# Decoder layer: causal masks as products added to the scores, later casts of the weights, and sums of the softmax without a stop in DRAM

## Chip, cores and metric
One program runs on all 8 cores of one Trainium2 chip. The metric is the device time of the slowest core in microseconds (us). Two cores share one of the four sequences of the batch.

## The reference, cut to what matters
The layer takes x of 4 x 8192 x 1024 and 256 memory tokens per sequence. After a LayerNorm one wide projection gives pool values u and gate pz, queries, keys and values of a differential attention with gate dz, memory queries mq with gate mz, and three merge gates g. The attention is the costly part:

```
sc = einsum(q, k) * scale                     # 8 heads, 2 maps each, 32 wide
bias = -slope[h] * (q_pos - k_pos)            # slope 2**-(h+1)
sc = where(q_pos >= k_pos, sc + bias, -inf)   # causal
p = softmax(sc); a = p[map 0] - lam * p[map 1]
att = rms_norm(a @ v) * (1 - lam_init)
```

Branch A is a causal mean over windows of 2, 4, 8 and 16 tokens, branch C attends to the memory tokens. Each branch is gated by SiLU, projected (y), weighted by a sigmoid gate and summed; an output projection (out), the residual and a second LayerNorm follow.

## The kernel before
**Tiling.** A sequence has 64 blocks of 128 tokens; the two cores of a sequence own 32 blocks each, four of every eight (PART: 0, 3, 4, 7 and 1, 2, 5, 6). A core computes queries and outputs of its own blocks only, and keys and values of all. It works in eight slots j; slot j brings 512 own and 512 other tokens, and its queries meet the keys of slots 0 to j. An attention step (Step) is one head, one slot of keys, one rank (`own` or `oth`) and up to two key tiles of 128; steps that the distance penalty makes negligible are left out. Slots 0 to 7 have 32, 61, 82, 100, 116, 130, 142 and 154 steps. A tile whose keys are of the slot of the queries is called `edge`; only there does the causal mask matter.

**One step.** TensorE multiplies keys by queries for two tiles and two maps, as four products of 32 rows, one in each row group of the array, into PSUM banks 0 to 3 (line 1217). For heads 0 to 2 (`EXACT` = 3) the distance penalty is added as 7-row products from the tables TK and TQ (line 1227); in edge tiles of the other rank one more set adds -30000 where a whole block lies ahead of the queries (line 1236). ScalarE takes the exponential of each tile (line 1448) into one of two buffers `pt`. In own edge tiles VectorE multiplies the 128 diagonal columns of both maps by a 0/1 triangle (line 1551); in edge tiles of the other rank of heads 3 to 7 it scales 128 columns by 0 or 1 (line 1554). The values' product (line 1258, four of them of full height) waits for that, and adds up in banks 4 and 5 over the head. Banks 0 to 3 are single, so the scores of a step wait for the exponentials of the step ahead of it.

**The end of a head pair.** Heads go in the order 1, 0, 3, 2, and so on. The first head's sums and values are copied to EA (line 1563), the second's to `er` and EA (lines 1570, 1572). SP writes the two rows of sums to DRAM (`suma`, `sumb`: sumd), reads them back as a 128x16 tile `esc` (E1, line 2087), VectorE takes reciprocals (line 1577), SP writes them to DRAM and reads them back spread over 128 partitions (lines 2094, 2100), and then VectorE forms the difference of the maps (lines 1585 on). The next pair's first copy to EA waits for that difference.

**Fill.** Everything else (transposes line 1300, projections, gates, y and out line 1183) is cut into groups that TensorE does between steps through banks 6 and 7: `lead` is work of slot j and preparation of slot j+1, `rest` is the gates, y and out of slot j-1 (the `tail`).

**What sets the order.** A planner on the host (class Plan) runs through the whole program once with fixed costs per operation. From its due times each engine gets one list, which it works off in order; semaphores guard every dependency. A list's order never changes on the chip, so a due time sets a place behind other work, not a time. SP's list holds all hardware DMAs, with their waits; GpSimd's holds its computations and the software DMAs, which alone can convert types.

**Weights.** They come as float32. GpSimd issues 18 casts, DRAM to DRAM, to bfloat16 copies (line 1820): each four blocks of 128x1024, or the matrix of v, or a half of the branch or output weights. SP then loads blocks from the copies, behind a wait for the cast's semaphore (line 1926). For what is needed earlier, `direct` keys, GpSimd loads the block itself and converts on the way (lines 1828, 1831): k, q, v, mq, u, dz, mz, pz of slot 0, the halo's u, and the memory's mk and mv.

Of the kernel before, what the change touches and what calls it, by code (L numbers as in the profile page):

```python
# [7 lines left out]
F32 = mybir.dt.float32  # L8
BF16 = mybir.dt.bfloat16
AF = mybir.ActivationFunctionType  # L10
ALU = mybir.AluOpType
# [17 lines left out]
NEG_BIG = -30000.0  # L29
# [239 lines left out]
def cast_order():  # L269
    out = [("v",)] + [cast_of((kind, 1, 0)) for kind in ("k", "q", "dz", "mq", "mz", "u", "pz")]  # L270
# [42 lines left out]
class Plan:  # L313


    def __init__(self):
# [26 lines left out]
        for i, c in enumerate(self.casts):  # L343
            self.cast_at[c] = CAST_FROM + CAST_GAP * i
            self.book("pool", self.cast_at[c], ("cast", c), 0.6)
# [59 lines left out]
    def ready(self, item):  # L405
# [253 lines left out]
    def step_cost(self, s):  # L659
        n = max(t.hi - t.lo for t in s.tiles) / 2400.0  # L660
        sc = 0.1 + n * (2 if s.h < EXACT else 1) + (n * 0.5 if s.h < EXACT and any(t.edge for t in s.tiles) else 0)
# [4 lines left out]
    def scores(self, s):  # L666
# [9 lines left out]
        for i, t in enumerate(s.tiles):  # L676
            if t.edge and not (t.st == "oth" and s.h < EXACT):
                ready = max(ready, self.book("dve", ends[i] + 0.18, ("M", s, i)) + 0.2)
# [17 lines left out]
    def ending(self, s):  # L696
# [17 lines left out]
        t = self.issue_dma(t, ("E1", j, hp), 2.3)  # L714
# [77 lines left out]
    def drain(self, which):  # L792
        while which or self.part_way:
            if self.urgent():
                continue
# [9 lines left out]
    def run(self):  # L805
# [79 lines left out]
        while self.rest or self.after or self.part_way:  # L885
            if self.urgent():
                continue
# [63 lines left out]
def build():  # L951
# [39 lines left out]
    sumd = nc.dram_tensor("sumd", [2, 1024], F32).ap()  # L991
# [123 lines left out]
    for n in ("gb", "const", "csmall", "csmall2", "mem", "sum", "sumc", "rec", "recb", "uhst0", "uhst1",  # L1115
# [39 lines left out]
    def tensor_program(e):  # L1155
# [41 lines left out]
        for item, part in PE:  # L1197
            kind = item[0]
            if kind == "S":
# [12 lines left out]
                small = s.h < EXACT  # L1212
                edge = [x for x in parts if small and x[0].edge and x[0].st == "oth"]
                for t, par, c in parts:
                    g = 2 * par + c
                    k0 = (256 if t.st == "own" else 0) + t.kt // 2 * 128
                    ins = e.matmul(ps[:, g * 512 + t.lo:g * 512 + t.hi], lhsT=kb[32 * g:32 * g + 32, k0:k0 + 128],  # L1217
                                   rhs=(QT if par == s.h % 2 else QX)[32 * g:32 * g + 32, s.h // 2, t.lo:t.hi],
                                   start=True, stop=not small,
                                   tile_position=(32 * g, 0))  # L1220
                    if not small and c:
                        ins.then_inc(pe, 1)
                        nPE.mark(("scores", s.no, par))
                if small:
                    for t, par, c in parts:
                        g = 2 * par + c
                        ins = e.matmul(ps[:, g * 512 + t.lo:g * 512 + t.hi], lhsT=TK[32 * g:32 * g + 7, s.h * 128:s.h * 128 + 128],
                                       rhs=TQ[32 * g:32 * g + 7, t.lo:t.hi], start=False, stop=not edge,
# [1017 lines left out]
```

## Time and profile before
| what | value |
|---|---|
| median of 3 runs | 2986.97 us (2985.37 to 3222.8) |
| profiled execution, its own time | 2974.96 us |
| its span, slowest core | 2973.4 us (cores 2950.5 to 2973.4) |
| TensorE, VectorE, ScalarE, GpSimd busy | 83%, 48%, 59%, 17% |
| DMA | 415.26 MB, mean 140 GB/s |
| mean granted clock, die 0 and 1 | 0.927, 0.932 |

Busy shares are means over stages that differ; the slices of the page and the tables of stretches show the stages. First exponentials of the slots are at 122, 432, 637, 898, 1206, 1558, 1956 and 2391 us, and the attention ends at 2846 us. TensorE's clock has two levels, 1.2 and 2.4 GHz; the rows give the mean granted clock of a stretch as a share of the full one.

### The profile page before, as it was taken

The numbers are of one execution on the slowest core, as the hardware profiler recorded it, in microseconds if no ns is written. First come the engines' busy times: TensorE is split into PE (matmuls) and PEld (weight loads), VectorE is DVE, ScalarE is ACT, GpSimd is POOL, SyncE is SP. The second block draws the span as 40 slices with busy tenths as digits, with TensorE's granted clock in tenths as the row PEclk, the third lists the DMA queues.
The fourth block names the chain that finished last, engine by engine and source line by source line (L and its number), as shares of the span: only waits on it lengthen the run. The fifth ranks groups of instructions, "written<-read, shape, count | busy, mean of one in ns | idle before, by whom it ended". The sixth has DMA issues, their size and how long they took to land.

```text
span 2973.4 us, 52637 instructions; the slowest of 8 cores (2950.5 to 2973.4 us)
## 1 busy us (share of the span) xinstructions
PE 2472.7 (83%) x14668; PEld 1049.4 (35%) x14668; DVE 1438.8 (48%) x2364; ACT 1759.9 (59%) x2099; POOL 509.0 (17%) x506
## 2 busy tenths in 40 slices
PE   4466668798798988888998888988899989899867
PEld 2122223343343433333333333333333334334323
DVE  5154616745626564555445554355553354443514
ACT  1123226666576766666776766767677757777721
POOL 3021301200201121113101121111121111112202
PEclk9766789999899999999999999999999999999969
DMA  9797984553454456434564346445444643543434
GB/s 201 130 141 130 162 184 132 157 145 92 141 141 118 118 158 172 131 102 139 168 174 118 104 139 188 124 128 144 139 142 126 183 134 99 162 132 100 130 119 140
DMA packets 439821, 415.26 MB, mean 140 GB/s; under 512 B 262368, under 2 KB 344928, under 8 KB 433696
## 3 DMA queue, kind: packets, MB, share of 16 engines
q1 hardware_dynamic: 431424, 379.35, 44.5%
q0 software_dynamic: 8128, 32.54, 8.3%
q8 instruction: 142, 2.33, 0.3%
q14 instruction: 127, 1.04, 0.1%
HBM read 367.26 MB, written 92.80 MB: 155 GB/s over the span
## 4 chain that ended last, share of the span: by engine, by line
PE 57%; DVE 12%; issue 9%; DMA 9%; ACT 6%; POOL 4%; SPq 2%; DVEq 0%; POOLq 0%; ACTq 0%
PE ps L1183 29%; PE ps L1258 17%; PE ps L1217 7%; ACT sb_pt L1448 6%; DMA sb_er<-recd 2%; POOL sb_mvr L1857 2%; DMA ktd<-sb_sto 1%; DMA vd<-sb_sto 1%; POOL sb_mvr L1853 1%; DVE sb_stt L1489 1%; PE ps L1280 1%; DVE sb_row L1640 1%; DVE sb_stt L1491 1%; DMA od<-sb_sto 1%; DMA sb_esc<-sumd 1%
## 5 line engine op out<-in xcount | busy, mean ns | idle before, releaser
L1448 ACT ACTIVATE sb_pt<-ps,sb_small 128x1024 bf16<-128x1024 f32 (+3 forms) x1604 | 1476.3, 971 | 554.9 <-PE ps L1217 417.5
L1258 PE MATMUL ps<-sb_pt,sb_vbuf 128*128 128x512 bf16 (+3 forms) x3208 | 761.4, 360 | 135.6 <-DVE sb_pt L1551 46.9
L1183 PE MATMUL ps<-sb_xT,sb_wr 128*128 128x512 bf16 x1792 | 483.3, 408 | 67.3 <-ACT sb_sto L1400 22.8
L1258 PEld LDWEIGHTS ps<-sb_pt,sb_vbuf 128*128 128x128 bf16 x3208 | 248.8, 99 | 500.0 <-issue 365.7
L1183 PE MATMUL ps<-sb_xTt,sb_wr 128*128 128x512 bf16 x1536 | 391.2, 385 | 13.0 <-DMA sb_wr<-wbf_cb 3.5
L1217 PE MATMUL ps<-sb_QX,sb_kbuf 32*128 32x512 bf16 (+3 forms) x1600 | 290.3, 358 | 66.5 <-ACT sb_pt L1448 56.1
L1217 PE MATMUL ps<-sb_QT,sb_kbuf 32*128 32x512 bf16 (+3 forms) x1608 | 290.5, 356 | 52.2 <-ACT sb_pt L1448 44.9
L1183 PEld LDWEIGHTS ps<-sb_xT,sb_wr 128*128 128x128 bf16 x1792 | 178.4, 103 | 292.9 <-issue 141.9
L1853 POOL TENSOR_SCALAR sb_mvr<-sb_mvr 128x1 f32<-128x1 f32 x100 | 60.8, 608 | 918.4 <-DVE sb_mvr L1494 881.6
L1183 PEld LDWEIGHTS ps<-sb_xTt,sb_wr 128*128 128x128 bf16 x1536 | 147.4, 99 | 188.2 <-issue 32.2
L1183 PE MATMUL ps<-sb_Ot,sb_wbr 128*128 128x512 bf16 x768 | 198.3, 383 | 4.1 <-DVE sb_fb L1691 1.5
L1777 DVE SCALAR_TENSOR_TENSOR sb_fb<-sb_fb,ps 128x512 f32<-128x512 f32 x192 | 131.4, 685 | 125.9 <-PE ps L1183 119.2
L1888 POOL TENSOR_TENSOR sb_fb<-sb_fb 128x512 f32<-128x512 f32 x64 | 82.2, 1285 | 630.1 <-DVE sb_fb L1777 630.1
L1455 ACT ACTIVATE sb_fb<-sb_fb 128x512 f32<-128x512 f32 x96 | 60.4, 630 | 214.4 <-DVE sb_fb L1670 205.2
L1769 DVE TENSOR_SCALAR sb_fb<-ps,sb_small 128x512 f32<-128x512 f32 x102 | 76.5, 750 | 198.9 <-PE ps L1183 198.6
L1217 PEld LDWEIGHTS ps<-sb_QX,sb_kbuf 32*128 32x128 bf16 x1600 | 80.7, 91 | 237.9 <-issue 236.2
L1217 PEld LDWEIGHTS ps<-sb_QT,sb_kbuf 32*128 32x128 bf16 x1608 | 80.7, 91 | 214.1 <-issue 212.5
L1897 POOL TENSOR_TENSOR sb_merged<-sb_fb 128x512 bf16<-128x512 f32 x64 | 82.3, 1286 | 351.3 <-DVE sb_fb L1777 299.7
L1551 DVE TENSOR_TENSOR sb_pt<-sb_pt,sb_maskb 128x256 bf16<-128x256 bf16 x256 | 79.4, 323 | 110.1 <-ACT sb_pt L1448 107.1
L1183 PE MATMUL ps<-sb_wv,sb_merged 128*128 128x512 bf16 x528 | 127.2, 380 | 4.9 <-POOL sb_merged L1897 3.1
L1400 ACT ACTIVATE sb_sto<-ps 128x512 bf16<-128x512 f32 x79 | 46.6, 598 | 139.1 <-PE ps L1183 65.1
L1670 DVE COPY sb_fb<-ps 128x512 f32<-128x512 f32 x96 | 65.9, 687 | 110.8 <-PE ps L1183 110.5
(122 smaller groups left out, 2565.0 us busy)
## 6 DMA issues: line engine op xcount, KB each, us to landing
sb_wr<-wbf_cb SPq DMA_DIRECT2D x388, 256.0 KB, 3.7
sb_kbuf<-ktd SPq DMA_DIRECT2D x218, 128.0 KB, 3.3
sb_vbuf<-vd SPq DMA_DIRECT2D x218, 128.0 KB, 3.5
sb_wbr<-wbf_br SPq DMA_DIRECT2D x64, 384.0 KB, 4.1
sb_row<-x_own SPq DMA_DIRECT2D x32, 512.0 KB, 5.3
sb_row<-x_oth SPq DMA_DIRECT2D x32, 512.0 KB, 5.1
hres<-sb_row SPq DMA_DIRECT2D x32, 512.0 KB, 3.1
sb_er<-recd SPq DMA_DIRECT2D x64, 256.0 KB, 4.7
```

The source lines that it names most:

```text
L1183: ins = e.matmul(bank(k, n), lhsT=pairs[i][0], rhs=pairs[i][1], start=(i == 0), stop=(i == len(pairs) - 1))
L1217: ins = e.matmul(ps[:, g * 512 + t.lo:g * 512 + t.hi], lhsT=kb[32 * g:32 * g + 32, k0:k0 + 128], rhs=(QT if par == s.h % 2 else QX)[32 * g ...
L1258: ins = e.matmul(ps[:, (4 + c) * 512 + t.lo:(4 + c) * 512 + t.hi], lhsT=vb[:, kv, :], rhs=pt[:, t.kt % 2, c * 512 + t.lo:c * 512 + t.hi], ...
L1448: e.activation(out=pt[:, par, :].rearrange("p (c q) -> p c q", c=2)[:, :, t.lo:t.hi], in_=ps[:, 2 * par * 512:(2 * par + 2) * 512].rearran ...
L1455: e.activation(out=fb[FB[("zt",) + item[1:]]][:, :], in_=fb[FB[("zx",) + item[1:]]][:, :], func=AF.Tanh, scale=0.5).then_inc(act, 1)
L1551: e.tensor_tensor(out=part, in0=part, in1=maskb[:, :].unsqueeze(1).to_broadcast([128, 2, 128]), op=ALU.mult).then_inc(dve, 1)
L1670: e.tensor_copy(out=fb[FB[key]][:, :], in_=psum(item)).then_inc(dve, 1)
L1769: e.tensor_scalar(out=fb[FB[item]][:, :], in0=psum(item), scalar1=bg[:, n * 8 + dt_:n * 8 + dt_ + 1], scalar2=None, op0=ALU.add).then_inc( ...
L1777: e.scalar_tensor_tensor(out=t[:, :], in0=t[:, :], scalar=1.0, in1=psum(item), op0=ALU.add, op1=ALU.mult).then_inc(dve, 1)
L1853: e.tensor_scalar(out=mv[:, 2:3], in0=mv[:, 1:2], scalar1=LN_EPS if key[0] == "ln" else 4.0 * LN_EPS, scalar2=None, op0=ALU.add).then_inc( ...
L1888: e.tensor_tensor(out=m0[:, :], in0=m0[:, :], in1=m1[:, :], op=ALU.add).then_inc(pool, 1)
L1897: e.tensor_tensor(out=merged[:, dt_, :], in0=m0[:, :], in1=m2[:, :], op=ALU.add).then_inc(pool, 1)
```

## The change
**Casts and direct loads.** The casts' due times are written out one by one. The first five are now the blocks of u, dz, mq, mz and pz (70 to 130), then v, k, q (160 to 190); the other ten (gates, branch, output) lie at 300 to 520. Only mk, mv, and slot 0's k, v and q stay direct, 12 blocks and two matrices; the other 24 blocks go by cast and SP. Direct loads are planned longer ahead.

**Masks.** The scores of a step are made in four stages: keys, distance (heads 0 to 2), ahead (edge tiles of the other rank, now all heads, 128 columns of the block alone), diagonal (own edge tiles, all heads: a 128x128 table of 0 and -30000 times the identity, onto 128 columns). VectorE's two operations and the values' wait for them are gone.

**Sums.** `suma` and `sumb` write from one partition straight into the halves of `esc`; E1 and sumd are gone. `suma` waits for the write of the previous pair's reciprocals.

**Planner.** Its costs follow, and while it waits for a head pair's end it may place fill.

```diff
-CAST_FROM, CAST_GAP, CAST_LANDS = 45.0, 13.0, 22.0
+CAST_AT = (70.0, 85.0, 100.0, 115.0, 130.0, 160.0, 175.0, 190.0, 300.0, 320.0, 345.0, 370.0, 395.0, 420.0, 445.0, 470.0, 495.0,
+           520.0)
+CAST_LANDS = 24.0
 def direct(key):
-    return key[0] in ("mk", "mv", "uh") or (key[0] in ("k", "v", "q", "mq", "u") and key[1] == 0) \
-        or (key[0] in ("dz", "mz", "pz") and key[1] == 0)
+    return key[0] in ("mk", "mv") or (key[0] in ("k", "v", "q") and key[1] == 0)
...
-    out = [("v",)] + [cast_of((kind, 1, 0)) for kind in ("k", "q", "dz", "mq", "mz", "u", "pz")]
+    out = [cast_of((kind, 1, 0)) for kind in ("u", "dz", "mq", "mz", "pz")] + [("v",)] + [cast_of((kind, 1, 0)) for kind in ("k", "q")]
...
-            if not direct(key[1]):
+            if direct(key[1]):
+                at = max(at, self.soonest(key[0]) + 2.0 * LANDS[key[0]] + 2.0)
+            else:
                 at = max(at, self.cast_at[cast_of(key[1])] + CAST_LANDS + LANDS[key[0]])
...
             while any(a[1] == "chain" for a in self.after):
-                if not self.urgent():
+                if not self.urgent() and not self.fill():
                     self.t += 0.1
...
+                ahead = max(ahead, 26.0) if ring != "row" and direct(key) else ahead
...
+                stage = {t: ["keys"] + ["distance"] * (s.h < EXACT) + ["ahead" if t.st == "oth" else "diagonal"] * t.edge
+                         for t in s.tiles}
+                for what in ("keys", "distance", "ahead", "diagonal"):
                     for t, par, c in parts:
...
+                        elif what == "ahead":
+                            k0 = (EXACT + t.kt) * 128
+                            ins = e.matmul(ps[:, g * 512 + q0:g * 512 + q0 + 128], lhsT=TK[rows, k0:k0 + 128],
+                                           rhs=TQ[rows, q0:q0 + 128], start=False, stop=True, tile_position=(32 * g, 0))
+                        else:
+                            ins = e.matmul(ps[:, g * 512 + q0:g * 512 + q0 + 128], lhsT=maskb[:, :], rhs=ident[:, :],
+                                           start=False, stop=True)
...
-                if masked:
-                    e.wait_ge(dve, nDVE["mask", s.no, masked[-1].kt % 2])
...
                 if key != (0, 0):
-                    e.wait_ge(S["sumc"], N["sumc"][(key[0], key[1] - 1) if key[1] else (key[0] - 1, 3)])
-                e.dma_start(out=sumd[1:2, :], in_=EA[0:1, :, :].rearrange("p c q -> p (c q)")).then_inc(S["sum"], 16)
+                    e.wait_ge(S["rec"], N["rec"][(key[0], key[1] - 1) if key[1] else (key[0] - 1, 3)])
+                e.dma_start(out=esc[64:128, :], in_=EA[0:1, :, :].rearrange("p c (a b) -> p (c a) b", b=16)).then_inc(S["sum"], 16)
...
-                e.dma_start(out=esc[:, :], in_=sumd.rearrange("g (a b) -> (g a) b", b=16)).then_inc(S["sumc"], 16)
...
-    mask = (kk <= qq).astype(f)
+    mask = np.where(qq > kk, NEG_BIG, 0.0).astype(f)
```

## Rows read from the trace of the kernel before
**Rows 1.** The page: busy us and share; tenths busy in 40 slices.
```profile
PE 2472.7 (83%) x14668; PEld 1049.4 (35%) x14668; DVE 1438.8 (48%) x2364; ACT 1759.9 (59%) x2099; POOL 509.0 (17%) x506
PE   4466668798798988888998888988899989899867
...
DMA  9797984553454456434564346445444643543434
```

**Rows 2.** Stretches: length; busy PE, PEld, DVE, ACT, POOL; clock, DMA share, GB/s.
```profile
51.00:121.00 70.00, 33.09 (x139) 13.79 (x137) 7.44 (x9) 10.07 (x17) 9.59 (x15) 0.73 0.98 142
121.00:431.00 310.00, 185.58 (x982) 84.72 (x984) 132.78 (x240) 78.77 (x116) 59.96 (x76) 0.71 0.84 151
431.00:637.00 206.00, 173.90 (x1175) 79.54 (x1168) 119.37 (x215) 128.36 (x167) 31.59 (x30) 0.93 0.53 149
...
1206.00:2846.00 1640.00, 1482.00 (x8796) 611.65 (x8793) 799.33 (x1273) 1143.24 (x1314) 271.61 (x248) 0.97 0.47 134
```

**Rows 3.** The chain of waits, before 200 us: start, us, what.
```profile
51.16 42.61 DMA ktd<-sb_sto
...
94.57 22.15 DMA vd<-sb_sto
...
176.43 17.00 DMA sb_esc<-sumd
```

**Rows 4.** DMA queues in 121 to 431 us: packets, MB, share of 16 engines.
```profile
q0 software_dynamic: 4304, 22.28, 54.7%
q1 hardware_dynamic: 24601, 24.21, 29.4%
```

**Rows 5.** Line 1820: landings of the casts.
```profile
DMA to landing us min/median/max: 9.4/16.7/42.6
```

**Rows 6.** GpSimd in order of time: direct load of v, first, third, fourth and last casts.
```profile
43.10 0.62 POOL L1831 DMA_DIRECT2D sb_wv<-w_v  x1
...
53.41 0.61 POOL L1820 DMA_DIRECT2D wbf_v<-w_v  x1
...
72.09 0.99 POOL L1820 DMA_DIRECT2D wbf_cb<-w_cb  x2
...
371.82 1.08 POOL L1820 DMA_DIRECT2D wbf_out<-w_out  x2
```

**Rows 7.** Waits: us, times, longest; the last row is of 0 to 450 us.
```profile
ACT sb_pt L1448 <- PE ps L1217: 417.5, 418, 10.6
...
PE ps L1258 <- DVE sb_pt L1551: 46.9, 21, 9.2
...
PE ps L1258 <- DVE sb_pt L1554: 24.6, 14, 9.0
...
PE ps L1258 <- DVE sb_pt L1551: 18.5, 4, 9.2
```

**Rows 8.** Groups of VectorE's masks: busy us, mean ns, idle before.
```profile
L1551 DVE TENSOR_TENSOR sb_pt<-sb_pt,sb_maskb 128x256 bf16<-128x256 bf16 x256 | 79.4, 323 | 110.1 <-ACT sb_pt L1448 107.1
...
L1554 DVE TENSOR_SCALAR sb_pt<-sb_pt,sb_small 128x256 bf16<-128x256 bf16 x160 | 49.0, 321 | 107.4 <-ACT sb_pt L1448 105.5
```

**Rows 9.** Groups of 7-row products by form; one run of eight transposes, by time.
```profile
L1236 PE MATMUL ps<-sb_TQ,sb_TK 7*128 7x384 bf16 x76 | 8.5, 351 | 0.0
...
L1236 PE MATMUL ps<-sb_TQ,sb_TK 7*128 7x128 bf16 x48 | 5.5, 225 | 0.0
...
2089.62 0.61 PE L1300 MATMUL ps<-sb_ident,sb_xn 128*128 128x128 bf16 x8
```

**Rows 10.** TensorE in order of time: one step's scores, then four value products.
```profile
1257.05 0.39 PE L1217 MATMUL ps<-sb_QX,sb_kbuf 32*128 32x512 bf16 x2
...
1257.38 1.04 PE L1258 MATMUL ps<-sb_pt,sb_vbuf 128*128 128x512 bf16 x4
```

**Rows 11.** Waits for the read of sums; VectorE at the last head pair.
```profile
DVE sb_esc L1577 <- DMA sb_esc<-sumd: 35.3, 14, 15.6
...
2851.31 0.25 DVE L1577 RECIPROCAL sb_esc<-sb_esc 128x16 f32<-128x16 f32 x1 [2.34 <-DMA sb_esc<-sumd]
```

More of the change, by code:

```diff
@@ L342, in __init__ @@
         self.cast_at = {}
-        for i, c in enumerate(self.casts):
-            self.cast_at[c] = CAST_FROM + CAST_GAP * i
-            self.book("pool", self.cast_at[c], ("cast", c), 0.6)
+        for c, t in zip(self.casts, CAST_AT):
+            self.cast_at[c] = t
+            self.book("pool", t, ("cast", c), 0.6)
         self.run()
@@ L660, in step_cost @@
         n = max(t.hi - t.lo for t in s.tiles) / 2400.0
-        sc = 0.1 + n * (2 if s.h < EXACT else 1) + (n * 0.5 if s.h < EXACT and any(t.edge for t in s.tiles) else 0)
+        sc = 0.1 + n * (2 if s.h < EXACT else 1) + sum({"oth": 0.03, "own": 0.16}[t.st] for t in s.tiles if t.edge)
         va = 0.1 + sum(2 * (t.hi - t.lo) / 2400.0 for t in s.tiles)
@@ L675, in scores @@
         ready = end + 0.18
-        for i, t in enumerate(s.tiles):
-            if t.edge and not (t.st == "oth" and s.h < EXACT):
-                ready = max(ready, self.book("dve", ends[i] + 0.18, ("M", s, i)) + 0.2)
         self.done["exp", s.no] = end + 0.18
@@ L793, in drain @@
         while which or self.part_way:
+            assert self.t < 5000.0, (which[:3], self.part_way)
             if self.urgent():
@@ L885, in run @@
         while self.rest or self.after or self.part_way:
+            assert self.t < 5000.0, (self.rest[:3], self.after)
             if self.urgent():
@@ L1114, in build @@
         N["cast", c] = Tally(16)
-    for n in ("gb", "const", "csmall", "csmall2", "mem", "sum", "sumc", "rec", "recb", "uhst0", "uhst1",
+    for n in ("gb", "const", "csmall", "csmall2", "mem", "sum", "rec", "recb", "uhst0", "uhst1",
               "uhst2", "uhst3", "uhs", "xst", "xt", "ot", "qdup0", "qdup1", "qdup2", "qdup3"):
@@ L1211, in tensor_program @@
                 free(*[2 * par + c for _, par, c in parts])
[L1212 to L1223, printed above, removed]
@@ L1231, in tensor_program @@
                             ins.then_inc(pe, 1)
                             nPE.mark(("scores", s.no, par))
-                for t, par, c in edge:
-                    g = 2 * par + c
-                    k0 = (EXACT + t.kt) * 128
-                    ins = e.matmul(ps[:, g * 512 + t.lo:g * 512 + t.hi], lhsT=TK[32 * g:32 * g + 7, k0:k0 + 128],
-                                   rhs=TQ[32 * g:32 * g + 7, t.lo:t.hi], start=False, stop=True, tile_position=(32 * g, 0))
-                    if c:
-                        ins.then_inc(pe, 1)
-                        nPE.mark(("scores", s.no, par))
@@ L1248, in tensor_program @@
                 e.wait_ge(act, nACT["exp", s.no, s.tiles[-1].kt % 2])
-                masked = [t for t in s.tiles if t.edge and (t.st == "own" or s.h >= EXACT)]
-                if masked:
-                    e.wait_ge(dve, nDVE["mask", s.no, masked[-1].kt % 2])
                 vb, pt = vbufs[par0][vk], PTs[s.no % 2]
@@ L1540, in vector_program @@
                 lam()
-            elif kind == "M":
-                _, s, i = item
-                pt = PTs[s.no % 2]
-                for t in s.tiles[i:i + 1]:
-                    par, b0 = t.kt % 2, t.kt * 128
-                    part = pt[:, par, :].rearrange("p (c q) -> p c q", c=2)[:, :, b0:b0 + 128]
-                    if not t.edge or (t.st == "oth" and s.h < EXACT):
-                        continue
-                    e.wait_ge(act, nACT["exp", s.no, par])
-                    if t.st == "own":
-                        e.tensor_tensor(out=part, in0=part, in1=maskb[:, :].unsqueeze(1).to_broadcast([128, 2, 128]),
-                                        op=ALU.mult).then_inc(dve, 1)
-                    else:
-                        e.tensor_scalar(out=part, in0=part, scalar1=okm[:, t.kt:t.kt + 1], scalar2=None,
-                                        op0=ALU.mult).then_inc(dve, 1)
-                    nDVE.mark(("mask", s.no, par))
             elif kind == "E0a":
```

31 lines of the change are left out of this document (16 added, 15 removed).

## The prediction
> **What bounds the kernel now.** The page's busy line gives TensorE 83% of the span, ScalarE 59%, VectorE 48% [rows 1]. The strip of slices says where the missing share lies: in the first six or seven of 40 slices (74 us each) TensorE is at 4 to 6 tenths, the DMA engines at 7 to 9; from the eighth slice on TensorE is at 8 to 9 tenths and DMA at 4 to 5. So there are two kernels to judge: a start that waits for transfers, and a long steady part that TensorE bounds.
>
> The table of stretches [rows 2] cuts at the first exponentials of slots 0, 1 and 2 (121, 431 and 637 us). TensorE's work at full clock is busy time times granted clock: slot 0 does 185.58 x 0.71 = 132 us of it in 310 us, a rate of 0.425; slot 1 does 162 in 206 (0.785); slots 4 to 7 do 1437 in 1640 (0.88). The DMA share is 0.84 in slot 0 and 0.53 in slot 1.
>
> The chain of waits [rows 3] names what slot 0 waits for. A store of 64 KB of keys holds the chain for 42.6 us, a store of values for 22.2, and 8 KB of sums that are read back for 17.0. The queue rows of the stretch [rows 4] say what is in their way: the software queue, GpSimd's, is 54.7% of the DMA engines' time for 22.28 MB. That is 170 us, 7.6 us per MB; the hardware queue moved 24.21 MB for 29.4%, 91 us, 3.8 us per MB. On that queue stand the 18 casts of weights from float32 to bfloat16 (about 1.05 MB written each) and the direct loads of single blocks. Casts were issued between 53 and 373 us, the last ones just before slot 1 began [rows 6].
>
> In the steady part the two waits this change is about are small: TensorE sat idle 46.9 us for VectorE's masks of own blocks and 24.6 us for those of the other rank's; 18.5 us of that lies before 450 us [rows 7].
>
> **The change part by part.** My sums are made against the profiled execution (2974.96 us), which is 12.0 us under the median of the runs, 2986.97. I take the difference from the sum and put it on the median.
>
> *The start of the attention.* Between 43 and 74 us GpSimd issues the direct loads of v and mv (2.1 MB), six of single blocks (1.6) and, between the first two rows of casts, four casts (4.2) [rows 6]: 2.1 + 1.6 + 4.2 = 7.9 MB, and the stall that the chain shows from 51.2 to 116.7 us is the time these take. After the change none of the four casts is due before 70 us. Two (u, dz) are by 85, so of 7.9 MB between 3.7 and 5.8 stand ahead of the last stored values: 66 us become 31 to 48. I take 40, a gain of 26: the attention starts at 95. The longer lead that direct loads get in the plan falls on blocks that wait for transposes anyway; I cost it at nothing, and at 5 us if that cover is gone.
>
> *Slot 0.* The 20 blocks of mq, u, dz, mz, pz and the 4 of the halo are no longer read as float32 by GpSimd but as bfloat16 by SP. 24 blocks are 6.3 MB: 48 us of DMA engine time at 7.6 us per MB become 24 at 3.8. Each adds an issue on SP (0.3 to 0.5 us, 24 of them, 10 us in all), which hides where SP has nothing due; behind a wait for a cast, every store behind it waits too. Eight casts stand at 70 to 190, then none until 300. Until about 205 I leave slot 0 at its old rate: 110 us x 0.425 = 47 us of the 132. The other 85 run without a software queue. Ends: 0.425 as before, 0.785 as slot 1. Slot 0 has 32 short steps and serial ends of head pairs, so I take 0.6, the middle: 142 us. It ends at 347 instead of 431, a gain of 84 (the 26 included).
>
> *Slot 1.* The other ten casts now lie at 300 to 520, under slot 1, that is 80 us of DMA time in some 220, a share of 0.36 upon 0.53. If the rate fell by the slope between slots 1 and 0 (0.36 for a share of 0.547), it would be 0.55 and slot 1 would last 295 us, 89 more. If only that part of the slope is the casts' which I took for slot 0 (0.6 to 0.425), the rate is 0.67 and slot 1 lasts 241, 35 more. I take 35: net 49. A second way to the same number: from 51 to 637 us the DMA engines work 69 + 260 + 109 = 438 us; less 24 that is 414. At slot 0's share of 0.84 this lasts 493 us, a gain of 93; at the old mean of 0.75, 553 us, a gain of 33; at the middle, 0.79, 62. The start gives between 49 and 62; I take **58**, bounds 0 and 93.
>
> *The masks.* Removed are 256 products and 160 scalings on VectorE, 128 us of its time [rows 8]. It is no bound, but TensorE's waits for them go: 71.5 less 18.5 in the start is 53 us. Behind a mask stands the exponential it masks, 0.3 us earlier at the least (one mask's time), and where the long waits (9 us) are, VectorE was itself stuck behind something else; I count two thirds, 35. Added for the other rank's blocks are 7-row products on 128 columns in 80 steps of heads 3 to 7. Four row tiles run side by side, so a set lengthens a step by one product's distance of 0.056 us (below), 5 us in all. In the 48 steps of heads 0 to 2 the same products shrink to 128 columns from up to 512; the commonest form, 384, lasts 351 ns and the smallest 225 [rows 9], at most 0.126 us a step, and a quarter have 128 already: 4 us less. Added for own blocks are 4 full 128x128 products in each of 128 steps. The nearest row is that of transposes [rows 9]: eight of them, each with its own weights, in 0.61 us; with 0.22 for one product's passage that is 0.056 us apart. 128 x 4 x 0.056 = 29 us. TensorE is busy 0.90 of the steady part, so I count it whole. Net: -35 + 5 - 4 + 29 = **-5**, bounds -52 (all 53 us of waits go, and idle time hides the 29) and +44 (no wait less, and the 43 of the next paragraph).
>
> A full-height product behind four row tiles costs more than its columns: the values' first product starts 0.33 us after the scores' first, where the values' own products of as many columns are (1.04 - 0.39) / 3 = 0.22 us apart [rows 10]. Before, this turn came after the scores; now it comes ahead of the diagonal product, and the exponential waits for it: 0.11 + 0.22 us later in each own step. The Trainium skill (TensorEngine Tiling (Array Packing), Key Properties) says a change of tiling mode drains the engine. By that rule the turn is only moved, as each own step had one already, and the sum stays; if each step paid it twice it would be 43 us instead of 29. The row shows the turn, and no row shows whether it is paid again.
>
> *The sums.* The ends of 32 head pairs lose one transfer: sums go into the 128x16 tile directly, not by DRAM. Its price shows at the last pair: VectorE sat idle 2.34 us until the read had landed, with nothing beside it [rows 11]. VectorE waited 35.3 us for that read in 14 of the 32, the longest 15.6 [rows 11]; that one is in slot 0, counted already. The bounds are 0 and the other 20. I take 2 at the end and 5 elsewhere. SP loses an issue with its two waits. The wait moved to the first store (for the previous pair's reciprocals to be out) is long met, since its own wait, the first head's accumulator, comes after the previous difference. VectorE at 48% instead of 44% also empties PSUM a little late; 4 us for that, bounds 0 and 10.
>
> Sum: -58 - 5 - 7 - 4 = **-74 us**: 2901 against the profiled time, **2913** against the median.
>
> **The rivals.** *(A) The stall is moved, not removed.* What speaks for it: casts cost 7.6 us per MB wherever they stand, and slot 1 at 0.53 + 0.36 would be as full as slot 0 was. The chain shows small transfers that suffer whenever the software queue is full. The Trainium skill (DMA: Bandwidth & Descriptors, Queues, rings and completion order) has each DMA engine take turns between queue rows, a packet at a time. By that, a waiting store pays for casts in slot 1 as in slot 0; the stores of the chain [rows 3] agree. Against: slot 1's loads are issued well ahead, and its chain of sums lies beside twice the steps. Time: slot 1 pays the 89 us of the slope, the start nets +5, the rest -16: 2976. *(B) A transfer in SP's queue waits for its cast,* the slower side. SP issues in order; a load of a gate block stands behind a wait for its cast, and stores, keys and values stand behind it. The plan allows 24 us from a cast's due time; the casts' median landing is 17 us and the longest 42.6 [rows 5]. From a landing of 24 us on SP is held. If six of the ten needed in slot 1 land at 42.6, SP stands 6 x 18.6 = 112 us: -74 + 112 = +38, 3025. Against it: such waits are absent now, and 42.6 is a time with directs beside. *(C) The diagonal products cost 0.55 us a step* (0.33 for the turn and 0.22), because the exponential is what the step waits for: ScalarE waits 417.5 us for scores already [rows 7]. 70 us instead of 29: 2954. *(D) The start is nearly clean:* DMA at 0.84 throughout, gain 93, and all 53 us of mask waits: -93 - 23 - 11 = -127, 2860. *(E) The plan places the loads no earlier* than GpSimd did, and the casts, which stand in GpSimd's order behind its other work, slip as they do now (266 due, 373 issued): about 2975.
>
> **How the numbers follow.** Forecast 0.45, own range 2885 to 2940; A 0.18; B 0.10; C 0.09; D 0.15; E 0.03. A measurement here tells 2% from no change, that is 2927 and 3047. Of the forecast's 0.45 some 0.37 is under 2927, with D 0.52 faster. Slower than 3047 needs more of B than I priced, or A with the masks at their bound; I leave it 0.07. The rest, 0.41, is within 2%. The range 2855 to 2985 holds the forecast, two thirds of D, most of A, and C and E: 0.8.
>
> **What would show it.** The first scores near 95 us instead of 121. First exponential of slot 1: near 347 (A: about the same, B too); of slot 2: near 580 (A 630, B later). Software queue empty between about 205 and 300. SP waits for casts in slot 1: none by my sum; over 50 us means B. No waits of TensorE for masks; ScalarE's wait for the diagonal line under 40 us in total (C: over 60). Distance between the diagonal products 56 ns; over 100 would break the sum of the masks. VectorE's busy time down by 128 us. It is wrong as a whole if slot 2 starts after 620, or if slots 2 to 7 take more than 10 us longer than their 2209 us (637 to 2846).

## The result and the profile after
The change makes the kernel faster: the ratio to the kernel before is 0.9737, 95% interval 0.9695 to 0.9779. The median of its four executions is 3024.8 us, outside my range of 2855 to 2985, and the median of before in the same set is 3079.09; in both sets half of the executions have a die at a lower granted clock (0.80 to 0.81 in the change's) and are longer, for which my forecast had no term, and the ratios and the times given below leave such executions out. What is left is 2905.49 and 2909.97 us (the profiled one) against a forecast of 2913. The total is near the forecast; its parts are not. The ratio rests on two executions of each kernel, so its interval is 66 to 91 us of some 2985, and every difference below that is taken against the change by ratios carries these 12 us either way; in plain times such differences come out some 5 us smaller.

The page of after: busy us and share of the span, then DMA's tenths in 40 slices.
```profile
PE 2472.8 (85%) x15500; PEld 1074.9 (37%) x15500; DVE 1345.5 (46%) x1994; ACT 1749.8 (60%) x2080; POOL 506.9 (17%) x482
...
DMA  9775476764454456544564446444554564453444
```
Against [rows 1] TensorE is as long busy in a span 67 us shorter, VectorE 93 us less, and the DMA strip is down in slices 3 to 6.

The table of stretches of after, columns as in [rows 2], cut at the first exponentials of slots 0, 1, 2 and 3, and of slots 4 to 7:
```profile
51.00:110.00 59.00, 29.50 (x150) 13.70 (x148) 7.43 (x9) 10.46 (x17) 8.56 (x13) 0.77 0.91 153
110.00:370.00 260.00, 176.02 (x1084) 85.79 (x1081) 122.80 (x192) 79.03 (x115) 43.10 (x44) 0.81 0.58 143
370.00:601.00 231.00, 181.15 (x1265) 83.84 (x1264) 109.85 (x168) 124.74 (x162) 37.56 (x37) 0.88 0.71 168
601.00:870.00 269.00, 227.71 (x1530) 100.47 (x1529) 123.13 (x185) 169.54 (x209) 42.42 (x38) 0.91 0.53 134
1178.00:2780.00 1602.00, 1482.50 (x9242) 625.26 (x9236) 748.36 (x1091) 1141.08 (x1310) 277.52 (x249) 0.98 0.49 138
```
Slot 0 is 50 us shorter than in [rows 2], its DMA share 0.58 instead of 0.84. Slot 1 is 25 us longer at 0.71 instead of 0.53, slot 2 is 8 longer, and slots 4 to 7 are 38 shorter at a slightly higher clock. This is the slowest core, core 1; its slots 4 to 7 take 1600 us, those of the other seven 1592 to 1593, so that the medians of the next section show 46.

The DMA queues of after (packets, MB, share), first in slot 0, then in slot 1:
```profile
q1 hardware_dynamic: 28726, 30.52, 41.8%
q0 software_dynamic: 432, 6.55, 16.3%
...
q1 hardware_dynamic: 35553, 30.16, 46.7%
q0 software_dynamic: 368, 8.39, 24.3%
```
In slot 0 the software queue takes 42 us instead of 170 [rows 4]; its price is 6.5 us per MB, the hardware queue's 3.6. The chain of waits of after (start, us, what) still has a store in front of the attention:
```profile
83.75 22.97 DMA vd<-sb_sto
```
and GpSimd in order of time shows why, and when the last cast goes out:
```profile
72.01 1.02 POOL L1802 DMA_DIRECT2D wbf_cb<-w_cb  x2
...
681.36 0.61 POOL L1802 DMA_DIRECT2D wbf_out<-w_out  x1
```
The casts due at 70 and 85 both leave at 72, since nothing of GpSimd's list stands between them; the one due at 300 leaves at 391, the one due at 520 at 681. SP's queue waited for a cast once (us, times, longest), which ends rival B:
```profile
SPq L1907 <- DMA wbf_cb<-w_cb: 1.0, 1, 1.0
```
One of the forecast's signs came out on the side of rival C, ScalarE's wait for the diagonal line, which I wanted under 40 us and C over 60:
```profile
ACT sb_pt L1446 <- PE ps L1237: 106.5, 82, 10.2
```
The sign was badly chosen. The last product ahead of an exponential gets the whole wait for the step, so most of these waits stood on the keys' line before. ScalarE's four waits for scores (lines 1226, 1230, 1234 and 1237) are 540 us together, against 551 in the kernel before; what the diagonals cost has to come from the runs below.

### The profile page after: what moved, and what is told of

Read it like the earlier page. It is cut to its first block, busy times and chain, and to the rows that moved or that the text cites. A ratio compares the mean times of both kernels' runs of the same rounds, so it can differ in the third digit from the quotient of the medians.

```text
span 2906.9 us, 53241 instructions; the slowest of 8 cores (2889.6 to 2906.9 us)
## 1 busy us (share of the span) xinstructions
PE 2472.8 (85%) x15500; PEld 1074.9 (37%) x15500; DVE 1345.5 (46%) x1994; ACT 1749.8 (60%) x2080; POOL 506.9 (17%) x482
## 4 chain that ended last, share of the span: by engine, by line
PE 63%; DVE 11%; issue 8%; DMA 6%; ACT 5%; POOL 5%; SPq 2%; DVEq 0%; POOLq 0%; ACTq 0%
PE ps L1185 32%; PE ps L1256 18%; PE ps L1226 7%; ACT sb_pt L1446 5%; POOL sb_mvr L1835 2%; POOL sb_mvr L1839 1%; DMA sb_er<-recd 1%; PE ps L1278 1%; PE ps L1237 1%; DVE sb_row L1622 1%; DMA sb_esc<-sb_er 1%; DVE sb_stt L1487 1%; DVE sb_stt L1489 1%; PE ps L1269 1%; DMA vd<-sb_sto 1%
## 5 line engine op out<-in xcount | busy, mean ns | idle before, releaser
L1256 PE MATMUL ps<-sb_pt,sb_vbuf 128*128 128x512 bf16 (+3 forms) x3208 | 754.3, 357 | 74.4 <-DVE sb_ea L1545 44.1
L1185 PE MATMUL ps<-sb_xT,sb_wr 128*128 128x512 bf16 x1792 | 466.5, 396 | 38.4 <-DVE sb_fb L1652 13.5
L1835 POOL TENSOR_SCALAR sb_mvr<-sb_mvr 128x1 f32<-128x1 f32 x100 | 76.5, 765 | 836.0 <-DVE sb_mvr L1492 817.4
L1751 DVE TENSOR_SCALAR sb_fb<-ps,sb_small 128x512 f32<-128x512 f32 x123 | 92.3, 750 | 259.3 <-PE ps L1185 259.3
L1453 ACT ACTIVATE sb_fb<-sb_fb 128x512 f32<-128x512 f32 x96 | 60.4, 630 | 199.0 <-DVE sb_fb L1652 198.6
L1478 ACT ACTIVATE sb_fb<-sb_fb 128x512 f32<-128x512 f32 x123 | 77.5, 630 | 100.6 <-DVE sb_fb L1751 97.7
L1185 PEld LDWEIGHTS ps<-sb_Ot,sb_wbr 128*128 128x128 bf16 x768 | 74.2, 99 | 94.3 <-issue 13.6
```

The lines of the kernel that those rows point to most:

```text
L1185: ins = e.matmul(bank(k, n), lhsT=pairs[i][0], rhs=pairs[i][1], start=(i == 0), stop=(i == len(pairs) - 1))
L1256: ins = e.matmul(ps[:, (4 + c) * 512 + t.lo:(4 + c) * 512 + t.hi], lhsT=vb[:, kv, :], rhs=pt[:, t.kt % 2, c * 512 + t.lo:c * 512 + t.hi], ...
L1453: e.activation(out=fb[FB[("zt",) + item[1:]]][:, :], in_=fb[FB[("zx",) + item[1:]]][:, :], func=AF.Tanh, scale=0.5).then_inc(act, 1)
L1478: e.activation(out=t[:, :], in_=t[:, :], func=AF.Tanh, scale=0.5).then_inc(act, 1)
L1751: e.tensor_scalar(out=fb[FB[item]][:, :], in0=psum(item), scalar1=bg[:, n * 8 + dt_:n * 8 + dt_ + 1], scalar2=None, op0=ALU.add).then_inc( ...
L1835: e.tensor_scalar(out=mv[:, 2:3], in0=mv[:, 1:2], scalar1=LN_EPS if key[0] == "ln" else 4.0 * LN_EPS, scalar2=None, op0=ALU.add).then_inc( ...
```

## A budget of the time
For the experiments I use one table. In each profiled execution the stretch is cut at first exponentials; each entry is the median of the eight cores (for sums by DRAM, of cores 4 to 7). Idle is the time of slots 4 to 7 in which no product ran on TensorE, low the time of that stretch whose granted clock was the lower level; duration less idle less half of low is the work at full clock.

| kernel | slot 0 | slots 1-3 | slots 4-7 | idle | low | work |
|---|---|---|---|---|---|---|
| before | 302 | 767 | 1639 | 158 | 91 | 1436 |
| masks, old order | 299 | 756 | 1627 | 140 | 81 | 1447 |
| no masks, old order | 295 | 755 | 1619 | 143 | 89 | 1432 |
| sums, old order | 302 | 763 | 1636 | 157 | 90 | 1434 |
| casts alone | 263 | 813 | 1646 | 161 | 106 | 1432 |
| masks, own plan | 320 | 755 | 1632 | 142 | 88 | 1446 |
| sums, own plan | 313 | 790 | 1631 | 156 | 96 | 1427 |
| masks and sums | 329 | 770 | 1605 | 122 | 86 | 1440 |
| casts and masks | 249 | 803 | 1642 | 148 | 99 | 1445 |
| **after** | 258 | 808 | 1593 | 115 | 52 | 1452 |
| after, sums by DRAM | 260 | 818 | 1599 | 120 | 51 | 1454 |
| after, VectorE masks | 261 | 817 | 1601 | 140 | 46 | 1438 |
| after, casts under slot 0 | 289 | 791 | 1604 | 122 | 77 | 1444 |
| after, diagonals twice | 259 | 805 | 1601 | 113 | 45 | 1466 |
| after, other order 1 | 257 | 808 | 1603 | 122 | 80 | 1441 |
| after, other order 2 | 257 | 804 | 1596 | 117 | 50 | 1454 |
| after, first casts later | 267 | 805 | 1592 | 115 | 46 | 1454 |
| same, loads of mk and mv late | 267 | 810 | 1589 | 114 | 44 | 1453 |
| before, other order 1 | 297 | 777 | 1640 | 163 | 82 | 1436 |
| before, other order 2 | 297 | 780 | 1643 | 161 | 101 | 1432 |

The change's 46 us in slots 4 to 7 are 43 us less idle and 20 less for the clock, against 16 more work. Only the idle figure is firm: kernels that have the change's operations in other orders have 1441 to 1454 of work, less where low is large, so that halving low takes off too much. Differences of under some 10 us between clock and work show nothing by themselves.

## Experiments: one part alone
**Masks and sums in the order of before.** The plan is untouched, so every list keeps its order; only what is issued changes.
```diff
             elif kind == "M":
-                (wait for the exponential, product or scaling of its 128 columns)
+                continue
 # and the four stages of scores; or, for the second run, the old scores without any product in the masks' place
```


> The kernel before with the masks of the change alone: ahead and diagonal products, no VectorE masks, no wait of the values for them; the plan and so the order of every engine's list are those of before. The change gained 66 us, 36 of it before slot 2 and 30 in slots 2 to 7. Theory 1 (the 30 us are the masks): 20 to 35 us faster, all of it after slot 0, distance between diagonal products 56 ns. Theory 2 (my prediction: waits gone and products added about cancel): 0 to 10 us faster. Theory 3 (the 30 us come from the sums or from the new order of the lists): within 5 us of before.

> The kernel before without VectorE's masks and without products in their place (own diagonals, and the other rank's blocks of heads 3 to 7, stay unmasked); the plan is that of before. It is the most that dropping VectorE's masks can give. Theory 1: 50 to 65 us faster, so that the products of the run above cost about 30. Theory 2: 35 us faster. Theory 3: under 10 us faster, the masks' waits being replaced by waits for exponentials.

Measured: 0.9924 (0.9893 to 0.9954), 23 us of some 2985, and 0.9877 (0.9817 to 0.9937), 37 us; the second kernel leaves the causal mask of these blocks out, and only bounds what can be had. So the waits that go are worth 37 us in all, about the 35 that I counted, and the products cost 14. Both intervals together leave this 14 some 20 us either way; the run with the diagonals twice, below, gives 14 to 19. For the masks theory 1 holds (3 us of the 23 lie in slot 0), for the bound theory 2; my own price of the products, 29 + 5 - 4, was about double. Rival C's 70 us for them lies outside.

> The kernel before with only the sums written straight into the 128x16 tile, one transfer less in each of 32 head pairs; plan and order of before. Theory 1 (prediction): 7 us faster, 2 of it at the end, with more in slot 0 where the read back took 17 us: up to 20. Rival (the chain of sums stands beside other work except at the end): 2 us faster, slot 0 within 3 us of before.

```diff
-                e.dma_start(out=sumd[1:2, :], in_=EA[0:1, :, :] ...
+                e.dma_start(out=esc[64:128, :], in_=EA[0:1, :, :] ...
             elif kind == "E1":
-                (wait for both sums, read sumd into esc)
+                continue
```
Measured: 0.9978 (0.9956 to 1.0), 7 us, the forecast, with no gain at the interval's edge, and in slots 1 to 7, not in slot 0, which stays at 302: there the rival was right.

**Casts alone.** The new due times, order and `direct`, all else as before.

> The kernel before with the casts' due times, their order and the direct loads of the change; masks and sums as before. Theory 1: it has the whole of the start's gain: attention at 110 us, slot 1 at about 370, slot 2 at about 600, 36 us faster there and 30 to 45 us faster at the end. Rival (the sums without their stop in DRAM shorten slot 0, whose ends of head pairs are on the path): slot 1 not before 385, under 25 us faster at the end.

Measured: 1.0004 (0.9987 to 1.002). Neither theory as a whole: the start's gain is there (slot 1 begins at 371 us, slot 2 at 607), without any help of the sums, and is gone at the end. That is what rival A of the prediction said, for the casts without the rest. Stretches of this kernel, slots 1 and 4 to 7, columns as above:
```profile
371.00:607.00 236.00, 178.96 (x1164) 80.53 (x1162) 119.41 (x215) 128.18 (x166) 37.12 (x38) 0.88 0.75 170
...
1191.00:2840.00 1649.00, 1488.33 (x8796) 612.02 (x8794) 798.54 (x1273) 1146.53 (x1315) 271.39 (x248) 0.97 0.47 134
```
It is given back as 28 us in slot 1, under the casts, 18 in slots 2 and 3 together (767 to 813 in the table less the 28) and 7 in slots 4 to 7.

The three parts alone add to 30 us; the change is 78 (0.0263 x 2985), 66 at the least. Some 48 are missing.

## Experiments: parts together
```diff
 # masks with their costs in the plan; sums with a chain one transfer shorter and fill in the wait for it
-        for i, t in enumerate(s.tiles): ... ready = max(ready, self.book("dve", ends[i] + 0.18, ("M", s, i)) + 0.2)
-        t = self.issue_dma(t, ("E1", j, hp), 2.3)
-                if not self.urgent():
+                if not self.urgent() and not self.fill():
```


> Masks of the change with the plan's costs for them (no place for VectorE's masks, a longer scores step, values due right after the exponential); casts and sums as before. With the old order the masks gave 0.9924. Theory 1: the new order gives as much again, 0.982 to 0.987. Theory 2: within 0.002 of the run with the old order, 0.990 to 0.994.

> Sums of the change with the plan's chain one transfer shorter and the fill while a head pair's end is awaited; casts and masks as before. With the old order the sums gave 0.9978. Theory 1: 0.990 to 0.995, gained at slots 0 and 1 and at the first head pairs of each slot, where the plan let TensorE's time pass. Theory 2: within 0.002 of the run with the old order.

> The whole change except its first part: masks and sums of the change, with the plan's costs that belong to them and the fill at the end of a head pair, but casts and direct loads as before. The parts alone (masks 23 us, sums 7, casts 0, with the old order for the first two) add to 30 us, and the change gained 78; some 48 us belong to the lists' new order or to a pair of parts. Theory 1 (masks and sums pay once the plan knows of them; the casts give nothing at the end, as alone): ratio to before 0.970 to 0.980, slots 4 to 7 shorter by 40 us or more. Theory 2 (the casts' gain of 30 us at the start is kept only if the steady part has room, which masks and sums make): 0.984 to 0.988, so that the change is 25 us faster than this.

> Casts and masks of the change with the plan's costs, and the fill; the sums still stop in DRAM. Against the change it lacks the shorter chain alone. Theory 1 (casts give nothing at the end): as the masks alone with their plan, within 0.004. Theory 2 (casts pay where the masks make room): 0.976 to 0.981, and the sums are worth 7 us or less in the change.

Measured: masks with their plan 0.9983 (0.9959 to 1.0007), worse than in the old order; sums with their plan 1.0063 (1.0039 to 1.0087), slower than before; both together, old casts, 0.9969 (0.9933 to 1.0005); casts and masks without the sums 0.9892 (0.9849 to 0.9936). Theory 1 falls in each, since the plan is no free gain, and no theory 2 meets its figure.

The table says where it goes. Under the old casts slot 0 gets longer with the new plans, 302 to 320, 313 and 329 us. TensorE's wait behind a store, in the kernel with masks and sums and in the kernel before (us, times, longest):
```profile
PE ps L1179 <- ACT sb_sto L1392: 59.6, 6, 27.3
```
```profile
PE ps L1183 <- ACT sb_sto L1400: 46.7, 5, 19.1
```
And slot 0 of the kernel with masks and sums in order of time, VectorE, then TensorE:
```profile
279.41 0.25 DVE L1555 RECIPROCAL sb_esc<-sb_esc 128x16 f32<-128x16 f32 x1 [33.95 <-DMA sb_esc<-sb_er]
...
279.95 0.69 DVE L1669 COPY sb_fb<-ps 128x512 f32<-128x512 f32 x1
```
```profile
280.89 3.57 PE L1179 MATMUL ps<-sb_xT,sb_wr 128*128 128x512 bf16 x8 [32.97 <-DVE sb_fb L1669]
```
VectorE stands 34 us for a single transfer of sums, the copy that gives TensorE its bank back comes behind that in VectorE's list, and TensorE stands 33 us with it. Before, the longest wait for sums is 15.6 us [rows 11]. So these plans put other work of VectorE behind the chain of sums, where they expect it sooner, and under the old casts it comes late; that the casts are what makes it late is the comparison with the change, not this row. Under the new casts the same masks and sums leave slot 0 at 258. So the casts are worth nothing alone and 69 us on top of masks and sums (0.9969 to 0.9737). Theory 2 has the sign of this and a third of the size: 16 us come ahead of the attention (first exponential at 125 and 109), 71 in slot 0, 38 are given back in slots 1 to 3, and 12 more come in slots 4 to 7: 61 of the 69, as far as two profiled executions show it. Slots 4 to 7 needed experiments that leave the order of the change alone.

## Experiments: the order of the change kept
```diff
 # sums by DRAM: at the place of the second store of sums, after it
+                e.wait_ge(S["sum"], N["sum"][("b",) + key])
+                e.dma_start(out=esc[:, :], in_=sumd.rearrange("g (a b) -> (g a) b", b=16)).then_inc(S["sumc"], 16)
 # VectorE masks: put into its list at their due time, with no place booked for them
+                self.add("dve", ends[i] + 0.18, ("M", s, i))
 # diagonals twice: the product issued twice
 # casts under slot 0 (this one's order is its own)
-300.0, 320.0, 345.0, 370.0, 395.0, 420.0, 445.0, 470.0, 495.0, 520.0
+203.0, 216.0, 229.0, 242.0, 255.0, 268.0, 281.0, 294.0, 307.0, 320.0
```


> The change with its own plan and lists, but the sums go by DRAM again: the write, the wait and the read back stand where the second store of sums stood. With another order (casts and masks of the change, sums before) the change was 46 us faster than the kernel with the stop; alone, with the order of before, the sums gave 7 us. Theory 1 (the lists' order makes the 46 us): 5 to 15 us slower than the change, ratio to before 0.976 to 0.979. Theory 2 (the transfer itself sits on TensorE's path when the rest is fast): 35 us or more slower, 0.985 and up.

> The change with its own plan and lists, but VectorE masks again (own diagonals, and the other rank's blocks of heads 3 to 7), each at the due time that it would have in VectorE's list, and no products for them. Theory 1 (a mask is worth what it is in the order of before): 20 to 30 us slower than the change, 0.981 to 0.984. Theory 2 (the order, not the masks, carries the gain): within 10 us of the change, under 0.977.

> The change with each diagonal product made twice (the penalty is then -60000), 512 products of 128x128 more, same plan and lists. The prediction priced 512 of them at 29 us, 0.056 us each. Theory 1: 15 to 29 us slower than the change. Theory 2 (idle time of TensorE hides them): under 8 us. Rival C (a step waits for its turn in full): 40 us or more; the turn is there once already, so it would show here only if the distance between the products is over 100 ns.

> The change with its ten later casts due at 203 to 320, every 13 us, instead of 300 to 520; all else and the first eight as in the change. Theory 1 (a cast costs where it stands: rival A of the prediction): slot 0 longer by 20 to 30 us, slot 1 shorter by as much, and the end within 10 us of the change. Theory 2 (slot 0, with serial head pairs, pays more for a cast than slot 1 does): the start of slot 2 later by 20 us or more and the end by as much, 0.980 and up.

Measured: **sums by DRAM** 0.9841 (0.9813 to 0.987), 31 us slower than the change, between the theories and near the second. On core 7 VectorE waits 103.1 us for the sums (98.6 to 107.7 on cores 4 to 7), against 60 to 71 on the cores of the change and 35.3 in [rows 11] (us, times, longest):
```profile
DVE sb_esc L1560 <- DMA sb_esc<-sumd: 103.1, 27, 17.5
```
The same transfer costs four times its 7 us in the order of before. That the plan does not know of it is one reading; two others are not separated from it. The read back now stands right behind its store, so that SP's queue stands for that store (59.1 us in 32 waits on core 7, against 27.4 in 19 in the kernel before). And the surroundings are new: casts and masks without the sums, whose plan knows of the transfer, is 46 us behind the change. Of the loss the profiled execution shows 12 us in slots 0 to 3 (260 and 818 against 258 and 808) and 6 in slots 4 to 7; it is 13 us short of the ratio, within the ratios' intervals.

**VectorE masks** 0.9825 (0.9806 to 0.9844), 26 us slower than the change: theory 1. The masks are worth 23 us in the order of before and 26 in the change's, or 21 in plain times (2927.5 to 2932.37 us against 2905.49 and 2909.97): a result that carries over. In slots 4 to 7 idle rises from 115 to 140 and work falls by 14.

**Diagonals twice:** no ratio with an interval is on record; two executions took 2919.93 and 2923.39 us, the five of before in that set 2976.82 to 2986.39 with 2981.0 in the middle. That is 0.980, about 19 us above the change by the ratio and 14 in plain times, at the lower edge of theory 1. Work in slots 4 to 7 rises by 12 to 14 us (1466 against 1452 to 1454 where low is as small), as 256 products at 0.056 us should, and their duration by 8. Idle time covers only 2 us of it; where the rest went is not shown. The change in order of time, at an own step:
```profile
1510.70 0.39 PE L1226 MATMUL ps<-sb_QT,sb_kbuf 32*128 32x512 bf16 x2
...
1511.02 0.40 PE L1237 MATMUL ps<-sb_ident,sb_maskb 128*128 128x128 bf16 x4
1511.26 0.49 PE L1256 MATMUL ps<-sb_pt,sb_vbuf 128*128 128x256 bf16 x4
```
The four diagonal products take (1511.26 - 1511.02) / 4 = 0.06 us each, and the values follow them at that distance. Behind the four row tiles the first full product comes after 0.32 us, as the values did in [rows 10]. The turn is only moved ahead of the diagonals, not paid twice. The Trainium skill (TensorEngine Tiling (Array Packing), Key Properties) says that a change of tiling mode drains the engine; the row agrees, with one such turn. So rival C's price is not there.

**Casts under slot 0** 0.982 (0.9802 to 0.9838), 25 us slower than the change: theory 2. Slot 0 is 31 us longer, slots 1 to 3 are 17 shorter, slots 4 to 7 11 longer. These 11 are no more than another order makes (next section); the 14 in slots 0 to 3 are, since there other orders move a kernel by 8 us at most. Its chain has, beside seven casts issued from 264 to 334 us,
```profile
334.73 38.30 DMA od<-sb_sto
```
So the ten casts cost more in slot 0 than in slots 1 and 2; that TensorE has more other work there is my explanation, not a measurement.

## Experiments: is it luck?
```diff
 # one figure of the plan each: landing of the second store of sums, or the bound on fill ahead
-2.3
+2.4  (after), 2.2 (before)
-AHEAD_MAX 3.0
+AHEAD_MAX 2.9  (after, and before)
```


> The change, with one figure of the plan changed: the landing of the second store of sums is planned at 2.4 us instead of 2.3. No operation is added or left out; only the lists' order changes. In slots 4 to 7 the change is 46 us faster than before, and kernels with parts of it but other orders are 3 slower to 34 faster. Theory 1 (the order is a lottery of 10 to 25 us, part of the 46 us is luck): this one is 10 to 30 us slower than the change, ratio to before 0.977 to 0.984. Theory 2 (the gain of slots 4 to 7 is what masks and sums do together): 0.972 to 0.976.

> The change, with the plan's bound on how far fill may run ahead at 2.9 us instead of 3.0; only the lists' order changes, and less than in the run above. Theory 1: within 15 us of the change, 0.972 to 0.979. Theory 2: 0.972 to 0.976.

> The kernel before, with the landing of the second store of sums planned at 2.2 us instead of 2.3; only the order changes. Theory 1 (lottery): the ratio to before may be anything from 0.992 to 1.008, with slots 4 to 7 changed by more than 8 us. Theory 2: within 0.002 of 1.

> The kernel before, with the plan's bound on fill ahead at 2.9 us instead of 3.0; only the order changes. Theory 1: 0.992 to 1.008. Theory 2: within 0.002 of 1.

Measured: the change in other orders 0.9805 (0.9757 to 0.9853) and 0.9755 (0.972 to 0.9789); the kernel before in others 1.0052 (1.0023 to 1.0082) and 1.0037 (1.0019 to 1.0054). The order alone moves a kernel by 5 to 20 us (the 20 is 13 in plain times), so theory 2 in its narrow form falls; but slots 4 to 7 stay in two groups, 1639 to 1643 and 1593 to 1603, against theory 1's condition for the kernels of before. Luck makes some 10 of the 46 us there, not all. The ten kernels at 1589 to 1605 us (two of them follow) are just those whose plan has both the masks' and the sums' costs of the change, and the fill at a head pair's end (no run has the costs without the fill), whether or not the operations are as planned (VectorE masks 1601, sums by DRAM 1599). All with only one of the two in the plan stand at 1631 to 1642. What differs among the lists of these two groups I haven't found; only that it shows as idle time (with products as masks 113 to 122 against 140 to 148; with VectorE's masks 140 against 156 to 163) and in seven of the ten as a low clock of 44 to 52 us instead of 77 to 106.

## Experiments: the start
```diff
-CAST_AT = (70.0, 85.0, 100.0, 115.0, 130.0, 160.0, ...
+CAST_AT = (90.0, 100.0, 110.0, 120.0, 135.0, 160.0, ...
 # second run, as well: mk and mv keep their old lead
+... if ring != "row" and direct(key) and key[0] not in ("mk", "mv") else ahead
```


> The change with its first five casts due at 90, 100, 110, 120, 135 instead of 70 to 130, so that GpSimd issues the first two only behind its work for the halo's rows and not at 72 us. In the change a store of values waits from 83.8 to 106.7 us. Theory 1 (a store lands when the software queue has run dry, 7.6 us per MB: 2.1 MB less ahead of it are 16 us): the first exponential near 95 us instead of 110, the end 5 to 15 us earlier than the change, 0.969 to 0.972. Rival (the loads of mv and mk, 2.1 MB issued between 66 and 73 us, already hold the store): the first exponential not before 104, no gain at the end.

> The kernel above, and the direct loads of mv and mk get their old, shorter lead (14 and 22 us instead of 26). Theory 1: as above or 5 us earlier at the first exponential. Rival: the first exponential near 95 only here, since only here both the casts and mv are out of the store's way.

Measured: the first exponential at 90.9 and 90.2 us, against 110.3 in the change. The first run's chain and GpSimd:
```profile
74.36 12.54 DMA vd<-sb_sto
```
```profile
114.48 0.61 POOL L1802 DMA_DIRECT2D wbf_cb<-w_cb  x1
```
Theory 1 holds for the start: with two casts less on the software queue, 2.1 MB, the store goes out at 74.4 us instead of 83.8 and lands after 12.54 us instead of 22.97. The loads of mv and mk made no further difference; in the second run they went out at the same time, so their part isn't shown. The ratios are 0.9728 (0.9663 to 0.9793) and 0.9721 (0.9684 to 0.9758), the times 2894.6, 2895.06 and 2906.7 us, and 2895.1 to 2897.95. Of 19 us at the start, slot 0 loses 9 again (258 to 267) and slot 1 12 (232 to 244), and slot 2 gains 12 (269 to 257); what is left at its end is about 10. The last two need not be the casts': the change in other order 1, with its casts where they were, has 246 and 256 in these slots. Both beat before, but their intervals overlap the change's; that the second beats the change is likely (2895 to 2898 us against 2905 and 2910) and not shown.

## Why the prediction was right and wrong
- **The start of the attention: wrong by half.** 26 us forecast, 12 measured. I had 3.7 to 5.8 of 7.9 MB ahead of the last store, reading due times as times. In GpSimd's list nothing stood between 85 and the halo's rows, so both casts left at 72. At 5.8 MB my own sum still gives 18 us; for the other 6 no run has the cause. Moved behind that work, the casts gave 91 us, where I had said 95.
- **Slot 0: near.** 252 us forecast (95 to 347), 260 measured. The rate at full clock is 176.02 x 0.81 / 260 = 0.55, where I had composed 0.425 and 0.6, a mean of 0.52.
- **Slot 1: near. Slot 2: missed.** 35 us longer forecast, 25 measured, at a rate of 0.69 (0.67 forecast). But I ended the casts at 520; all ten slipped, the rival E of my list, to 391 to 681, and slot 2 lost 8 to 11 us. The start's net gain at slot 3's first exponential is 28 us on the slowest core (898 to 870) and 19 by the medians, not 58. Rival A's mechanism is at work: part of the casts' cost is moved with them, so that the gain is smaller than I forecast, though only with the casts alone down to nothing.
- **Masks: the term was mis-sized.** 5 us forecast, 23 to 26 measured. The waits were right (35 against 37). The products, counted at 29 whole because TensorE is busy 0.90, cost 14 to 19. Each of them takes the 0.056 us that I gave it, so counting them whole is the step that failed; that idle time hides the rest is not shown, as it shrinks by 2 or 3 us only. VectorE is freed by 93 us, not 128, partly since 21 more gate tiles, 16 us, fell to it (L1751 x123 against L1769 x102 before, 0.75 us each).
- **Sums and relief: 7 us right alone, wrong in the whole.** In the change's order the same transfer is worth 31 us. I priced an operation by who waits for it now, and did not ask who would wait for it in the new order.
- **What I had no term for:** the order. This is the step that failed most: I took a new plan to cost and give nothing. The plan with both changes takes some 25 to 35 us from slots 4 to 7, and it needs the new casts, or slot 0 pays 27 for it. That ten kernels fall into line by their plan is shown; what in the lists does it is open. The total met the forecast by luck: two misses, 30 us or more too much at the start and as much too little in the steady part, cancel. That the median lies outside my range has the reason given with the result.

## What to carry to other kernels
Where a host planner writes the order, price three things apart: the operation, the plan's belief in it, and the two together; a part tried alone with its own plan may show nothing (casts) or a loss (sums) and still carry the whole. A due time is a place in a queue: read from the trace what stands between two neighbours. And before trusting 0.5%, change a figure of the plan that has no meaning and see how far the time moves.

## What the runs showed of the hardware
Small stores on the hardware queue, whose medians over the kernel before are 1.8 to 3.3 us, land later the more the software queue has in flight: after 42.6 us with 7.9 MB issued around it (the store of keys at 51 us), after 23.0 with two casts fewer (values at 84 us), after 12.5 with two fewer again (values at 74 us), and after 38.3 behind the last casts of the kernel with casts under slot 0. The software queue, which carries mostly casts from DRAM to DRAM, costs 6.5 to 7.6 us of all 16 engines per MB, the hardware queue's loads and stores 3.6 to 3.8. By the Trainium skill (DMA: Bandwidth & Descriptors, Queues, rings and completion order) an engine takes turns between queue rows at each packet; these stores agree with it as far as they share the engines, and no run here shows the turns. In the step shown, full 128x128 products between four row tiles and the values come 0.06 us apart, with a turn of 0.32 us to the first, paid once.
